# A four-layer decoder trunk on eight cores: x loaded ahead of the weights, and branch C's input weights folded with the pooling weights on the chip

**Profile.** One profiled execution on the slowest core, in us unless ns is written; L12 is line 12 of the kernel. 1 busy time (PEld: TensorE's weight loads), 2 busy tenths in 40 slices (PEclk: granted clock), 3 DMA queues, 4 the chain that ended last, 5 costly groups with the idle time before them and its releaser, 6 DMA issues.

```text
span 2393.9 us, 43720 instructions; the slowest of 8 cores (2390.4 to 2393.9 us)
## 1 busy us (share of the span) xinstructions
PE 2319.7 (97%) x14172; PEld 1292.8 (54%) x14172; DVE 1641.6 (69%) x3315; ACT 838.6 (35%) x1564; POOL 100.3 (4%) x191
## 2 busy tenths in 40 slices
PE   2999999999999999999999999999999999999996
PEld 0444446666644445666654444566664444466663
DVE  3776677866757667776676667776676756767776
ACT  2343333433334323343233333343333432334331
POOL 0000000000000000000000000000000000000000
PEclk7999999999999999999999999999999999999998
DMA  9764575654555355565444546455444433444452
GB/s 229 148 126 76 89 123 93 89 98 83 87 97 87 71 89 99 95 104 85 83 86 83 95 80 114 75 91 99 87 82 82 76 72 71 93 86 68 96 106 72
DMA packets 54412, 225.56 MB, mean 94 GB/s; under 512 B 14960, under 2 KB 22000, under 8 KB 30896
## 3 DMA queue, kind: packets, MB, share of 16 engines
q0 software_dynamic: 26928, 192.43, 47.7%
q1 hardware_dynamic: 27264, 30.35, 4.3%
HBM read 405.14 MB, written 12.00 MB: 174 GB/s over the span
## 4 chain that ended last, share of the span: by engine, by line
PE 93%; DVE 3%; DMA 2%; SPq 1%; issue 1%; ACT 0%; DVEq 0%; ACTq 0%; POOLq 0%
PE bk L525 64%; PE bk L677 13%; PE bk L695 9%; PE bk L577 5%; DMA sb_xT<-xp 1%; PE side L539 1%; SPq L1271 1%; PE bk L626 1%; PE bk L640 1%; DVE sb_xT L918 0%; DMA sb_slot<-wa 0%; DVE sb_nwb L868 0%; DVE sb_rstd L869 0%; DVE sb_nwb L867 0%; ACT sb_hT L740 0%
## 5 line engine op out<-in xcount | busy, mean ns | idle before, releaser
L525 PE MATMUL bk<-sb_hT,sb_slot 128*128 128x512 bf16 (+2 forms) x8960 | 1658.6, 338 | 1.3 <-DVE sb_tmp L873 0.7
L525 PEld LDWEIGHTS bk<-sb_hT,sb_slot 128*128 128x128 bf16 x8960 | 872.7, 98 | 687.7 <-issue 5.8
L831 ACT ACTIVATE sb_tmp<-bk 128x512 f32<-128x512 f32 (+2 forms) x480 | 247.2, 515 | 694.4 <-PE bk L525 631.1
L1159 DVE SCALAR_TENSOR_TENSOR sb_tmp<-sb_tmp,bk 128x512 f32<-128x512 f32 (+2 forms) x480 | 277.4, 583 | 298.4 <-PE bk L677 256.6
L695 PE MATMUL bk<-sb_mg,sb_slot 128*128 128x512 bf16 (+2 forms) x1280 | 228.7, 341 | 0.0
L695 PEld LDWEIGHTS bk<-sb_mg,sb_slot 128*128 128x128 bf16 x1280 | 126.4, 99 | 100.0
L1252 POOL DMA_DIRECT2D sb_slot<-wm x160 | 85.7, 536 | 1950.0 <-PE bk L525 1403.0
L785 ACT ACTIVATE sb_tmp<-sb_zbuf,sb_colsT 128x512 f32<-128x512 f32 (+2 forms) x80 | 58.2, 728 | 231.8 <-DVE sb_zbuf L1018 231.8
L677 PE MATMUL bk<-sb_yA,sb_slot 128*128 128x384 bf16 (+2 forms) x640 | 137.8, 338 | 0.0
L677 PE MATMUL bk<-sb_yB,sb_slot 128*128 128x384 bf16 (+2 forms) x640 | 137.8, 338 | 0.0
L677 PE MATMUL bk<-sb_yC,sb_slot 128*128 128x384 bf16 (+2 forms) x640 | 137.8, 338 | 0.0
(11 more groups left out here) (122 smaller groups left out, 1639.4 us busy)
## 6 DMA issues: line engine op xcount, KB each, us to landing
sb_slot<-wm POOLq DMA_DIRECT2D x160, 1024.0 KB, 10.3
sb_slot<-wa POOLq DMA_DIRECT2D x22, 1024.0 KB, 9.4
sb_xT<-xp SPq DMA_DIRECT2D x2, 2048.0 KB, 29.5
sb_xT<-wa SPq DMA_DIRECT2D x2, 2048.0 KB, 32.3
yp<-sb_xT SPq DMA_DIRECT2D x4, 1024.0 KB, 10.8
sb_xT<-xp SPq DMA_DIRECT2D x2, 1536.0 KB, 28.8
yp<-sb_xT SPq DMA_DIRECT2D x4, 768.0 KB, 3.5
sb_lnv<-lnv SPq DMA_DIRECT2D x8, 256.0 KB, 13.2
```

What stands on the lines that cost most here:

```text
L525: ins = e.matmul(bk, weights(kc), self.hT[:, kc, c0:c0 + wd], start=kc == 0, stop=kc == KC - 1)
L831: e.activation(out=gt[:, 0:n], in_=got("bank", "p_gt", *k)[:, 0:n], func=AF.Tanh, scale=0.5).then_inc(S["gt"], 1)
L1159: e.scalar_tensor_tensor(out=gt[:, 0:n], in0=gt[:, 0:n], scalar=1.0, in1=got("bank", "p_br", *k)[:, 0:n], op0=ALU.add, op1=ALU.mult).then_ ...
```

**Starting point.**

- time, median of 3 runs: 2396.91 us (2395.53 to 2398.87)
- the profiled execution: time, span: 2395.63 us, 2393.9 us (cores 2390.4 to 2393.9)
- TensorE matmul busy: 2319.7 us (97%), 14172 products
- VectorE busy: 1641.6 us (69%)
- ScalarE busy: 838.6 us (35%)
- granted TensorE clock, mean of the span: 0.988
- TensorE busy in the first 1/40 of the span (60 us): 2 tenths, then 9
- share of the chain that ended last: PE 93%, DVE 3%, DMA 2%

**Task.**

```python
mod = jax.nn.silu(c) @ w_ada + b_ada
shift, scale, gate = jnp.split(mod[:, None, :], 3, axis=-1)
h = _rmsnorm(x, norm_g) * (1 + scale) + shift
p = h @ w_in                       # c_x, c_g: 512 columns each of w_in
...
pm, pool_new = _multiscale_pool(c_x, pool_prev, start)
# per group g of 128 channels, window w = 2, 4, 8, 16:
#   pm = (sum of the last w rows of c_x) / count - c_x
# pool_new = the last 15 rows of c_x (with pool_prev before them)
y_c = jnp.einsum('ntgi,gio->ntgo', pm.reshape(N, T, 4, 128), pool_w)
y_c = (y_c.reshape(N, T, 512) + pool_b) * pool_scale * jax.nn.silu(c_g)
...
x = x + gate * (merged @ w_out)
```

**Patch.** The second x tile of the first half is asked for before the adaLN pieces, the adaLN tiles wait for it, and the pieces are done in the order 0 to 3 after both sums of squares. For branch C the c_x weights of each layer also come transposed, as one more weight tile (T_CXT) in place of T_CX in the first half. 32 products of 128 columns per layer multiply them by the pooling weights (the folding), ScalarE copies the results to `cxw`, and c_x projected with `cxw` is pooled, so that the product of the pooled rows with the pooling weights is left out. As the state outputs want the rows without pooling weights, the second half computes the last 15 positions and the 16 samples once more with the plain weights (`p_cs`, through the side bank), and the sums of the sample states are multiplied by the pooling weights. The preparation of the sample states moves from the merge to branch A. The pooling weights are loaded layer by layer.

```diff
+
+
+def folds(h, m, ti):
+
+    return range(4 * m + 2 * ti - 8, 4 * m + 2 * ti - 6) if h == 0 and m >= 2 else ()
...
+                for i in folds(h, m, ti):
+                    group("p_f", (l, i), ("fold", l, i), (use("m", l, h, T_CXT),))
+                    mark("fold", l, i)
             mark("zc", l, h, m)
...
-                f = use("m", l, h, T_CX)
                 for ti in range(len(tiles)):
                     k = (l, h, g, ti)
-                    group("p_cx", k, ("cx",) + k, (f,))
+                    group("p_cx", k, ("cx",) + k)
                     mark("cx", *k)
-                    self.tmp("sc", k, ("sc", l, h, g, ti + 1) if ti < last else ("cxo", l, h, g))
-                    self.take("pm", "pm", k, ("p_yc",) + k)
+                    self.tmp("sc", k, ("yc",) + k)
                     marks(("sc", "pm"), *k)
-                mark("cxo", l, h, g)
+                if h == 0:
+                    mark("cxo", l, g)
             if g:
                 f = use("m", l, h, T_CG)
                 for ti in range(len(tiles)):
                     k = (l, h, g - 1, ti)
                     group("p_cg", k, ("c_si",) + k, (f,))
-                    group("p_yc", k, ("yc_b",) + k)
                     self.tmp("c_si", k, ("yc",) + k)
-                    self.tmp("yc_b", k, ("yc",) + k)
                     marks(("c_si", "yc_b", "yc"), *k)
+        if h == 1:
+            group("p_cs", (l,), ("cso", l), (use("m", l, h, T_CX),), ring="side")
+            mark("cso", l)
         place("C")
...
-        e.wait_ge(*at("scb"))
-        ada(0, 0)
         e.wait_ge(S["ones_set"], 1)
         mean_square(0, 0, 0, range(KC), "side")
-        ada(0, 2)
-        ada(0, 1)
-        ada(0, 3)
         mean_square(0, 0, 1, range(KC), "side")
+        e.wait_ge(*at("scb"))
+        for t in range(4):
+            ada(0, t)
...
+                        for i in folds(h, m, ti):
+                            if i == 0:
+                                e.wait_ge(*landed("m", l, h, T_CXT))
+                                e.wait_ge(S["pw_in"], 16 * (l + 1))
+                            wt = slot("m", l, h, T_CXT)
+                            bk = bank("p_f", l, i)
+                            for q in range(4):
+                                ins = e.matmul(bk[:, q * 128:(q + 1) * 128], wt[:, (4 * i + q) * 128:(4 * i + q + 1) * 128], self.pwb[:, i // 2, :], start=True, stop=True)
+                            ins.then_inc(S["p_f"], 1)
...
+                    for g in range(4):
+                        ins = e.matmul(bk[:, (4 + g) * NS:(5 + g) * NS], self.pwb[:, g, :], self.SpB[:, g, :], start=True, stop=True)
                     ins.then_inc(S["p_vt"], 1)
...
-                        w = slot("m", l, h, T_CX)
-                        e.wait_ge(*landed("m", l, h, T_CX))
+                        e.wait_ge(*at("fold", l, 2 * g + 1))
                         for ti, (c0, n, n_p) in enumerate(tiles):
                             bk = bank("p_cx", l, h, g, ti)
-                            project(bk[:, 0:n], lambda kc: w[:, (kc * 4 + g) * 128:(kc * 4 + g + 1) * 128], c0, n).then_inc(S["p_cx"], 1)
+                            project(bk[:, 0:n], lambda kc: self.cxw[:, (g * 8 + kc) * 128:(g * 8 + kc + 1) * 128], c0, n).then_inc(S["p_cx"], 1)
                     if g:
...
-                            bk = bank("p_yc", *k)
-                            e.wait_ge(*at("pm", *k))
-                            e.matmul(bk[:, 0:n], self.pwb[:, l * 4 + g - 1, :], got("pm", "pm", *k)[:, 0:n], start=True, stop=True).then_inc(S["p_yc"], 1)
+                if h == 1:
+                    bk = bank("p_cs", l, ring="side")
+                    w = slot("m", l, h, T_CX)
+                    e.wait_ge(*landed("m", l, h, T_CX))
+                    for g in range(4):
+                        ins = project(bk[:, g * (15 + NS):(g + 1) * (15 + NS)], lambda kc: w[:, (kc * 4 + g) * 128:(kc * 4 + g + 1) * 128], HALF - 15, 15 + NS)
+                    ins.then_inc(S["p_cs"], 1)
                 if "C" in places:
                     ada(*places["C"])
...
-        for kc in range(KC):
-            square(0, 0, 0, kc)
+        for ti in range(2):
+            for kc in range(KC):
+                square(0, 0, ti, kc)
         for t in (2, 3):
             e.wait_ge(S["wq_in%d" % t], 16)
             e.activation(out=self.wq[t - 2][:, 0:2048].rearrange("p (a b) -> p a b", a=2), in_=self.xT[:, 4 * t - 8:4 * t - 6, HALF:SEQ], func=AF.Copy).then_inc(S["wqa"], 1)
-        for kc in range(KC):
-            square(0, 0, 1, kc)
...
+                        for i in folds(h, m, ti):
+                            e.wait_ge(*at("p_f", l, i))
+                            e.activation(out=self.cxw[:, i * 512:(i + 1) * 512], in_=got("bank", "p_f", l, i)[:, :], func=AF.Copy).then_inc(S["fold"], 1)
...
-                            t = tile("tmp", "yc_b", *k)
-                            e.wait_ge(*at("p_yc", *k))
-                            e.activation(out=t[:, 0:n], in_=got("bank", "p_yc", *k)[:, 0:n], func=AF.Identity,
+                            t = got("tmp", "sc", *k)
+                            e.wait_ge(*at("pm", *k))
+                            e.activation(out=t[:, 0:n], in_=t[:, 0:n], func=AF.Identity,
                                          bias=self.pbs[:, l * 4 + g - 1:l * 4 + g], scale=self.col(O_PS + l * 4 + g - 1)).then_inc(S["yc_b"], 1)
...
-        modulation(0, 0)
         for piece in range(3):
             root(0, 0, 0, "side", piece)
         for kc in range(KC):
             t = tile("tmp", "hx", 0, 0, 0, kc)
             e.tensor_tensor(out=t[:, :], in0=self.xT[:, kc, 0:512], in1=self.rstd[:, 0:512], op=ALU.mult).then_inc(S["hx"], 1)
+        for piece in range(3):
+            root(0, 0, 1, "side", piece)
+        modulation(0, 0)
+        modulation(0, 1)
         for t in (2, 3):
             e.wait_ge(S["wq_in%d" % t], 16)
             e.tensor_copy(out=self.wq[t - 2][:, 2048:4096].rearrange("p (a b) -> p a b", a=2), in_=self.xT[:, 4 * t - 6:4 * t - 4, HALF:SEQ]).then_inc(S["wqd"], 1)
-            modulation(0, 2 if t == 2 else 1)
-        modulation(0, 3)
+            modulation(0, t)
         for kc in range(4):
             e.wait_ge(*at("hx", 0, 0, 0, kc))
             e.tensor_scalar(out=self.hT[:, kc, 0:512], in0=got("tmp", "hx", 0, 0, 0, kc)[:, :], scalar1=self.gsP[:, kc:kc + 1], scalar2=self.modT[:, 0, kc, 0:1],
                             op0=ALU.mult, op1=ALU.add).then_inc(S["h"], 1)
-        for piece in range(3):
-            root(0, 0, 1, "side", piece)
         for kc in range(KC):
...
+                    if h == 0 and m == 2:
+                        e.wait_ge(S["st_in"], 32 * (l + 1))
+                        for i in range(4):
+                            step(e.tensor_scalar(out=self.CP[:, i, :], in0=self.st[:, 1, i, :], scalar1=col(O_CW + (l * 3 + 1) * 4 + i),
+                                                 scalar2=col(O_CB + l * 4 + i), op0=ALU.mult, op1=ALU.add), "d_prep")
+                            ins = e.scalar_tensor_tensor(out=self.CP[:, i, :], in0=self.st[:, 0, i, :], scalar=col(O_CW + (l * 3 + 0) * 4 + i),
+                                                         in1=self.CP[:, i, :], op0=ALU.mult, op1=ALU.add)
+                        step(ins, "d_prep")
+                    if h == 0 and m == 3:
+                        for g, w in enumerate(POOL_WIN):
+                            step(e.tensor_reduce(out=self.SpT[:, g, :], in_=self.st[:, 18 - w:17, g, :].rearrange("p r n -> p n r"), axis=AX.X, op=ALU.add), "d_prep")
+                            ins = e.tensor_scalar(out=self.SpB[:, g, :], in0=self.SpT[:, g, :], scalar1=1.0 / w, scalar2=None, op0=ALU.mult)
+                        ins.then_inc(S["prep"], 1)
+                        e.wait_ge(*at("prep", l))
...
+
+                def pooled(g, ti, cx):
+
+                    k = (l, h, g, ti)
+                    c0, n, n_p = tiles[ti]
+                    w = POOL_WIN[g]
+                    s = got("tmp", "sc", *k)
+                    head = 16 if h == 0 and ti == 0 else 0
+                    if head:
+                        step(e.tensor_tensor(out=s[:, 0:16], in0=s[:, 0:16], in1=self.colsT[:, O_IC + g * 16:O_IC + (g + 1) * 16], op=ALU.mult), "d_pool")
+                        e.tensor_tensor(out=s[:, 0:16], in0=s[:, 0:16], in1=cx[:, 16:32], op=ALU.subtract)
+                    if n > n_p:
+                        e.scalar_tensor_tensor(out=s[:, n_p:n], in0=cx[:, 16 + HALF:16 + HW], scalar=1.0 / w - 1.0, in1=self.SpT[:, g, :], op0=ALU.mult, op1=ALU.add)
+                    e.scalar_tensor_tensor(out=s[:, head:n_p], in0=s[:, head:n_p], scalar=1.0 / w, in1=cx[:, 16 + c0 + head:16 + c0 + n_p],
+                                           op0=ALU.mult, op1=ALU.subtract).then_inc(S["pm"], 1)
...
                             s = tile("tmp", "sc", *k)
-                            pm = tile("pm", "pm", *k)
                             if ti:
...
```

(89 more changed lines are left out.)

**Forecast.** After its first 60 us the kernel was taken as TensorE-bound, before that as waiting for transfers. Terms -8.9 - 0.8 + 5 + 1 = -3.7, taken as about -5 with some side-bank wait hidden: 2392 us, 8 in 10 between 2384 and 2402.

**After the run.** The kernel now needs 1.6% more time.

The changed kernel takes 2436.74 us (median of 5 runs) against 2398.87 us of the kernel before in the same session: ratio 1.0164, 95% interval 1.0149 to 1.0179. The prediction was 2392 us, faster; the kernel is 1.6% slower. Two of the five runs of each kernel were in a slower state, in which the cores of a die show a lower granted clock; the ratio compares the other three (medians 2435.70 and 2396.91 us).

What follows compares the result with a forecast made beforehand.

Steps and rivals of the forecast that it cites:

- the new wait: Second half: adaLN product after branch C waits for the side bank, 1.5 to 2 us, 5 us in three layers.
- The start: Kernel start: both x tiles ahead of the adaLN pieces; first projection about 8 us earlier, with the pause -8.9 us.
- a pause of 0.9 us: Kernel start, at 71.9 us in the kernel before: a TensorE pause of 0.9 us that goes.
- The last adaLN piece: Kernel start: with both x tiles ahead, its weights land near 45 us, against 38.2 before.
- The weights of V: Kernel start: the tile for the first projection, asked for at 45 us, is in near 53.
- The exchange of products: TensorE work: 13.8 us of pooling products leave; 8.6 folding, 4.0 state rows and 0.4 samples come; net -0.8 us.
- Late weights: Layer 0, branch A: last weights asked for one tile of TensorE work later, 1 us added.
- The rival of the prediction: V weights land near 60, no start gain; late folding weights stall each layer 2 us: about 2409 us; slower 0.22.

**Why the prediction was wrong.**

It forecast 2392 us, 5 us faster; measured were 2436.74 us against 2398.87, 1.6% slower.

- **The main cause: a ring of ten work tiles that became too short.** The changed kernel keeps branch C's scan tiles until yC is multiplied. In the second half of a layer, with three tiles a group, a SiLU then needs the tile that the yC product of its own group frees; ScalarE's SiLUs waited 70.0 us for VectorE in all, and both engines ended branch C late. TensorE, which is 96% busy, waited for them 9.7 to 10.0 us in each of the first three layers, and in layer 3 its mixing and gating took 9.7 us longer. With nothing changed but four buffers of their own for the SiLU tiles the kernel took 2411.56 us, 25 us less, and the SiLUs waited 7.8 us in all.
- **The step that failed: the new wait was priced with the old schedule.** Branch C of the second half now ends with the state rows, which VectorE copies out of the side bank last of all. The prediction saw that the adaLN product behind branch C would wait for the side bank, and took VectorE and ScalarE to end where they ended before (454.1 us), 1.5 to 2 us behind TensorE, 5 us in three layers. Measured: 9.7 us in layer 0 and 29.4 us in three layers. Even by the old schedule the term was small: ScalarE's 454.1 us is 1.6 us behind TensorE's 452.5, and the multiply and the copy behind it took 0.9 us (456.66 to 457.55 in the changed kernel), so 2.5 us a layer or 7.5 us in three; with buffers of their own for the SiLU tiles 3.5 us a layer were measured. The change touches just what paces these two engines: what a tile of the ring is waiting for, and that was not followed. The diff has it in one line, the scan tile freed by `("yc",) + k` instead of by the next scan.
- **The side bank is where the wait shows, not its source.** With the state rows in another bank and the ring as it was the kernel took 2438.72 us, no gain; layer 3, which has no adaLN product there, lost 9.7 us in its mixing stage all the same. With both edits, the state rows in another bank and SiLU buffers of their own, it took 2400.08 us, 11.5 us below the SiLU buffers alone. So the two are in series: the ring's delay must go first, and then the side bank is worth 11.5 us, about twice the 5 us of the prediction.
- **The clock was left out.** After the 9.7 us wait of layer 0 the granted clock was 0.50 for the first 4.5 us of work (mixing products 1.92 us for 32, not 1.08), 2.3 us lost; layers 1 and 2 show the same clock there. With the SiLU buffers the waits were 3.5 us and half clock followed them too. The prediction counted waits as their length.
- **The start: right in kind, about half in size.** Forecast 8 us earlier plus a pause of 0.9 us, 8.9 in all; the first projection came 3.9 us earlier, branch A 5.1 us, and with nothing changed but the order of the start the kernel took 2394.36 us, 3.9 us less (ratio 0.9983). The last adaLN piece landed at 45.8 us, near the 45 forecast. The weights of V, the first projection, asked for at 46.2, took 10.9 us and not 8 until the product could start, at 57.1 instead of 53. That is the mis-sized term.
- **The exchange of products: right in kind, better than forecast.** Forecast 8.6 us for the folding, measured +7.1 us in branch A of the first halves; forecast a net of -0.8 us. Branch C of the first halves got 6.9 us shorter, and branch C of the second halves 0.86 us a layer, 3.4 us, once neither the ring nor the side bank stood in the way: net -3.2 us. But 6.0 us of waits for banks remain even then, in the mixing stage behind it, which got 8.7 us longer, so the folding as a whole costs 5.7 us (2400.08 against 2394.36 us with the start alone): even without its two large waits it does not pay.
- **Late weights: did not happen.** The 1 us for branch A's last weights in layer 0 is not there; branch A with the folding takes 57.94 us in layers 0, 1 and 2.
- **The rival of the prediction** (a start that gains nothing and stalls by late weights, 2409 us) had the sign, but not the cause.

**What to carry to other kernels.**

When a change makes a tile of a shared ring live longer, write down the turns of the ring for the largest number of tiles per group, and look whether an allocation can now wait for a product of its own group; here groups of three tiles in a ring of ten were enough. The Trainium skill, "Perfetto Trace Analysis", "Optimization Strategy", says that the same gap repeating on the engine that should be saturated can mean too few buffers; the trace agrees, with one gap of 9.7 to 10.0 us in each of the first three layers. And where TensorE is the limit, a semaphore behind the last work of another engine is priced by where that engine will end after the change, not where it ended before.

**What the runs showed of the hardware.**

With the SiLU tiles in buffers of their own, waits of 3.3 us were already followed by half clock. On the slowest core of that run, in layer 0:

```profile
445.50:448.80 3.30, 0.01 (x1) 0.04 (x2) 2.76 (x7) 1.87 (x4) 0.76 (x2) 0.89 0.64 84
448.80:452.00 3.20, 3.20 (x66) 2.83 (x67) 1.80 (x6) 0.00 (x0) 0.53 (x1) 0.50 0.99 164
452.00:462.00 10.00, 10.00 (x59) 6.09 (x58) 6.29 (x14) 4.12 (x8) 0.00 (x0) 0.86 1.09 148
```

The 0.86 of the last row is half clock up to 454.9 us and full clock behind it, so an idle stretch of 3.3 us was followed by 6.1 us of work at half clock, 3.0 us lost. On core 0 of the same run the clock was 0.50 from 449 to 452 us and 0.99 behind it, about 1.5 us lost. So a wait of one length cost different cores differently.

Short products, in the changed kernel (busy time, mean ns of one):

```profile
L599 PE MATMUL bk<-sb_pwb,sb_slot 128*128 128x128 bf16 x128 | 9.8, 219 | 0.0
...
L532 PE MATMUL side<-sb_hT,sb_slot 128*128 128x31 bf16 x128 | 3.9, 177 | 0.0
```

The 9.8 us over 128 are 77 ns for one of 128 columns with new weights each time, but a product runs out while the next one is under way: the stages with the folding grew by 7.1 us, 56 ns each (67 ns were forecast). A group of 32 products of 31 columns took 0.96 us, the same as 32 of adaLN's with 17 columns in the kernel before (0.96 us), so between these two widths the columns cost nothing.
